# Cached pages laid out two rows to a partition, keys copied first in sample attention, and three small moves in the convolution stage

## The chip, the cores and the metric

The program runs on one core of a Trainium2 chip. The metric is the device time of one execution in microseconds (us). A core has TensorE (PE: matmuls, with its weight loads shown apart as PEld), VectorE (DVE), ScalarE (ACT), GpSimd (POOL) and SyncE (SP), each with its own instruction stream. They share the on-chip memory (here mostly one large tile called arena, 128 partitions) and PE's accumulators (psum). Transfers between the chip's outer memory and arena are issued by an engine, here nearly all by SP and some by ACT, and carried by 16 DMA engines. Engines wait for one another on semaphores.

## What is computed

A two-layer decoder step over 512 prompt tokens and 8 samples of 4 tokens, width 1024, all in float32. Layer 0 mixes tokens with a convolution module of width 31; layer 1 with stick-breaking attention; after each stands a mixture of 32 experts. Cut to what matters here:

```python
def conv_module(x, hist, ...):
    a = x @ w_pw1 + b_pw1
    u = a[..., :D_MODEL] * sigmoid(a[..., D_MODEL:])
    full = concatenate([hist, u], axis=1)           # its last 30 rows are an output
    c = depthwise_conv(full, w_dw) + b_dw           # width 31
    c = silu(layernorm(c, ln_g, ln_b))
    return c @ w_pw2 + b_pw2, full[:, -30:]

def sb_sample(x, cache_k, cache_v, page_table, w_qkv, w_o, bias):
    q, k, v = qkv_proj(x, w_qkv)
    k_past = cache_k[page_table].reshape(B, 512, N_HEADS, HEAD_DIM)   # 4 pages of 128 rows per sample
    v_past = cache_v[page_table].reshape(B, 512, N_HEADS, HEAD_DIM)
    z = einsum(q, concat(k_past, k)) * HEAD_DIM**-0.5 + bias
    # A[t,s] = sigmoid(z_ts) * prod over s<j<t of (1 - sigmoid(z_tj)), strictly causal
    return (A @ concat(v_past, v)) @ w_o, k, v

def hier_moe(x, ...):     # coarse top-1 group, then top-2 of its 8 experts, 32 experts in all
    h = silu(x @ w_gate) * (x @ w_up);  y = (h * comb) @ w_down
```

## The kernel before, in words

The program is a row of stages: `stage_conv` (start-up, first norm, convolution layer), `stage_ffn` for layer 0, a norm, `stage_qkv`, `stage_sample_attention`, `stage_prompt_attention`, the output projection, `stage_ffn` for layer 1 and the final norm. The order of work on every engine is written out by hand, and each stage begins when all engines have left the one before it.

**Start-up (in `stage_conv`).** SP issues the loads of x: four blocks of 128 rows (L1352) and the 32 sample rows (L1353). It waits until all have landed and then issues the weights of the convolution, with the convolution's history `state_conv` between them (L1357: 120 partitions, two pieces of 4 KB each). ACT issues seven small loads of vectors into `rows` (L1550 to L1555); the first brings the 31 rows of `conv_w_dw`, 4 KB each. All seven count on one semaphore, `s_vec`. PE normalizes and turns block 0 (L1481), waits for all seven, turns the vectors (L1487), and turns the other blocks. Its first projection (L1444) needs all five blocks.

**End of the convolution (in `stage_conv`).** The eight channel tiles `C[:, ct]` are summed and squared (`squares`, L1579) on the way to the layer norm's statistics (`statistics`, L1470). Behind the last taps PE transposes the state rows that go out (L1509, L1510), and then takes the last statistics. ACT copies those rows out of psum (L1595, four copies) before the last `squares`. DVE works out mean and variance (L1729 to L1737), PE spreads them over the partitions (L1517), and DVE centres and scales four groups of tokens, all eight channel tiles of a group in one instruction (L1746, L1748). ACT applies Silu tile by tile (L1603), and PE multiplies (L1532). SP waits for the state copies, stores them, and then issues the first expert weights.

**Sample attention (`stage_sample_attention`).** Samples go in four pairs. A sample has four cached pages of keys and four of values, each 128 rows of 4 KB (512 KB). `load_pages` brings four pages of one sample in a loop on SP, one transfer for each: row r of the page goes to partition r. There is room for one pair of keys and one pair of values, so later pairs are loaded when the space is free: keys of the next pair when the old ones have been transposed (semaphore t), values when the products of the pair before have been made (semaphore av). The first two loads of keys and of values are issued already in `stage_qkv`.

For a pair, PE transposes the keys in 16 chunks (`keys_turned`, L785, four transposes of 128x128 for each chunk, into three psum banks in turn), ACT and DVE copy the chunks to `KS` (`keys_out`, L868 on DVE, L876 on ACT; `by_act` says who takes which), PE makes the scores (L799, L803), DVE and ACT the weights A (L952 to L967), PE transposes A (`weights_turned`, L812) and multiplies with the values (L826, L828). PE puts the transposes of the next pair between these. Ahead of the first pair, DVE clears two tiles (L935, L936), copies the queries (L915) and reduces the identity into small selectors (L939 to L943); POOL makes a mask (L763 to L769), which PE transposes (L842) and DVE copies (L946, L947).

## Time and profile before

| | us |
|---|---|
| median of 3 runs (1409.66 to 1414.42) | 1414.32 |
| the profiled execution | 1413.4 |
| its span, first to last instruction | 1411.6 |

| stretch of the span | us | PE busy | DMA share |
|---|---|---|---|
| 0 to 28, start-up | 28.0 | 14.29 | 0.66 |
| 28 to 200, convolution | 172.0 | 170.83 | 0.27 |
| 330 to 560, experts of layer 0 | 230.0 | 194.20 | 0.94 |
| 700 to 800, end of the projections | 100.0 | 94.77 | 0.28 |
| 800 to 860, sample attention | 60.0 | 44.52 | 0.72 |
| 860 to 950, sample, then prompt attention | 90.0 | 67.14 | 0.55 |

Two kinds of view are used. The timeline lists an engine's work in order, similar neighbours merged, with the idle time ahead of each row and what ended it. The windows give each engine's busy time in a stretch, the clock that TensorE was granted there (1.00 is full speed) and what the DMA engines did. Times are counted from the start of the span.

### The profile page before, as it was taken

How to read it: one execution, taken by the hardware profiler on the slowest of the kernel's cores; microseconds unless marked ns; L12 is line 12 of the kernel's file. 1: busy time of each engine (PE TensorE's matmuls, PEld its weight loads, DVE VectorE, ACT ScalarE, POOL GpSimd, SP SyncE). 2: the span in 40 equal slices, each digit the busy share in tenths (PEclk: the TensorE clock that was granted, in tenths of full speed). 3: DMA queues.
4: the chain of work that ended last, by engine and by line, in shares of the span. 5: the costliest groups of instructions: out<-in, count | busy, mean ns of one | idle time of the engine just before them, and what ended most of it. 6: DMA issues, size and time to landing. Idle time of an engine off the chain costs nothing. (4 is left out here: it accounts for less than half of the span.)

```text
span 1411.6 us, 15794 instructions
## 1 busy us (share of the span) xinstructions
PE 1165.0 (83%) x6078; PEld 677.9 (48%) x6078; DVE 527.0 (37%) x962; ACT 263.5 (19%) x485; POOL 126.6 (9%) x204
## 2 busy tenths in 40 slices
PE   6999997959988778199999875699999499888780
PEld 5776663533433332178888653255545343333320
DVE  2799984142322221400110352166611533222215
ACT  3111126210000000200100142056612100000002
POOL 1300010001111110000000100022300011111100
PEclk9999998979999999589999998789999699999995
DMA  7415007049999993532524177450061599999935
GB/s 212 82 31 176 3 1 319 35 148 418 419 420 421 421 421 154 193 120 92 207 102 145 55 243 276 143 172 0 0 283 64 192 416 419 420 421 420 417 122 206
DMA packets 97953, 310.89 MB, mean 220 GB/s; under 512 B 22194, under 2 KB 52658, under 8 KB 73288
## 3 DMA queue, kind: packets, MB, share of 16 engines
q1 hardware_dynamic: 87366, 287.41, 52.9%
q0 software_dynamic: 9216, 17.85, 3.3%
q10 hardware_dynamic: 1298, 4.62, 0.9%
q8 instruction: 50, 0.82, 0.2%
q14 instruction: 23, 0.19, 0.0%
HBM read 295.56 MB, written 29.02 MB: 230 GB/s over the span
## 5 line engine op out<-in xcount | busy, mean ns | idle before, releaser
L1866 PE MATMUL psum<-arena 128*64 128x512 f32 x1024 | 229.9, 601 | 3.2 <-DVE arena L2127 3.2
L1880 PE MATMUL psum<-arena 128*64 128x512 f32 x512 | 145.3, 719 | 66.8 <-DMA arena<-moe_w_down 62.9
L1866 PEld LDWEIGHTS psum<-arena 128*64 128x64 f32 x1024 | 81.1, 139 | 145.9 <-issue 141.9
L1444 PE MATMUL psum<-arena 128*128 128x272 f32 x512 | 121.0, 398 | 1.6 <-DVE arena L1654 1.0
L584 PE MATMUL psum<-arena 128*128 128x272 f32 x512 | 120.7, 399 | 1.0 <-PEq L384 1.0
L1706 DVE SCALAR_TENSOR_TENSOR arena<-arena,vec 128x512 f32<-128x512 f32 x169 | 113.3, 746 | 0.0
L1880 PEld LDWEIGHTS psum<-arena 128*64 128x64 f32 x512 | 45.1, 163 | 141.9 <-issue 136.4
L584 PEld LDWEIGHTS psum<-arena 128*128 128x128 f32 x512 | 99.0, 194 | 22.3 <-issue 1.4
L1444 PEld LDWEIGHTS psum<-arena 128*128 128x128 f32 x512 | 97.7, 192 | 23.6 <-issue 2.9
L2156 DVE TENSOR_TENSOR arena<-arena,psum 128x256 f32<-128x256 f32 x32 | 13.5, 421 | 217.1 <-ACT arena L2056 217.1
L2170 DVE COPY arena<-psum 128x512 f32<-128x512 f32 x32 | 22.1, 692 | 133.8 <-PE psum L1880 133.8
L2060 ACT ACTIVATE arena<-psum 128x512 f32<-128x512 f32 x32 | 19.1, 598 | 254.0 <-PE psum L1880 254.0
L1532 PE MATMUL psum<-arena 128*128 128x512 f32 x128 | 58.7, 614 | 3.3 <-ACT arena L1603 3.3
L1200 PE MATMUL psum<-arena 128*128 128x512 f32 x128 | 56.4, 595 | 2.0 <-PEq L146 2.0
L600 PE MATMUL psum<-arena 128*128 128x256 f32 x256 | 57.0, 380 | 0.0
L1458 PE MATMUL psum<-arena 128*128 128x512 f32 x126 | 55.5, 592 | 0.0
L2056 ACT ACTIVATE arena<-psum 128x256 f32<-128x256 f32 x32 | 12.3, 384 | 230.6 <-PE psum L1866 230.6
L1897 POOL DMA_INDIRECT rows_out<-arena x32 | 32.2, 1006 | 251.9 <-DVE arena L2170 251.9
L1893 POOL DMA_INDIRECT arena<-rows_in,arena x32 | 33.3, 1039 | 208.1 <-PE psum L1859 180.2
L600 PEld LDWEIGHTS psum<-arena 128*128 128x128 f32 x256 | 47.9, 190 | 6.3
L1147 POOL TENSOR_SCALAR_AFFINE_SELECT arena<-arena 128x128 f32<-128x128 f32 (+1 forms) x96 | 31.1, 349 | 201.2 <-DVE arena L1133 182.1
L785 PE MATMUL psum<-ident,arena 128*128 128x128 f32 x256 | 38.1, 302 | 12.6 <-DVE arena L868 5.6
(268 smaller groups left out, 1335.1 us busy)
## 6 DMA issues: line engine op xcount, KB each, us to landing
arena<-moe_w_gate SPq DMA_DIRECT2D x64, 1024.0 KB, 22.6
arena<-moe_w_up SPq DMA_DIRECT2D x64, 1024.0 KB, 28.4
arena<-moe_w_down SPq DMA_DIRECT2D x64, 1024.0 KB, 27.5
arena<-cache_k SPq DMA_DIRECT2D x32, 512.0 KB, 4.7
arena<-cache_v SPq DMA_DIRECT2D x32, 512.0 KB, 4.7
arena<-sb_w_qkv SPq DMA_DIRECT2D x12, 1024.0 KB, 6.0
arena<-conv_w_pw SPq DMA_DIRECT2D x16, 512.0 KB, 5.5
arena<-rows_out SPq DMA_DIRECT2D x16, 512.0 KB, 6.3
```

The source lines that it names most:

```text
L584: last = mm(K.ps[bank + n][:, 0:HALF], w[:, k, h * P:(h + 1) * P], HT[:, k, n * HALF:(n + 1) * HALF], start=(k == 0), stop=(k == KT - 1))
L600: last = mm(out[:, 0:CW], HT[:, k, b * P:(b + 1) * P], w[:, k, :], start=(k == 0), stop=(k == KT - 1))
L785: last_t = nc.tensor.transpose(K.ps[TB[i % 3]][:, g * P:(g + 1) * P], kp[u][:, g, k * P:(k + 1) * P], K.ident[:])
L1200: last = nc.tensor.matmul(K.ps[4 + i % 4][:], OT[:, k, b * P:(b + 1) * P], K.wo[:, k, n * 512:(n + 1) * 512], start=(k == 0), stop=(k == K ...
L1444: last = mm(K.ps[2 * h + n][:, 0:HALF], K.c_w[ct % 3][:, k, h, :], HT[:, k, n * HALF:(n + 1) * HALF], start=(k == 0), stop=(k == KT - 1))
L1458: last = mm(taps(ct)[:], diag[ct % 2][:, j, :], stream(ct, j), start=(j == 0), stop=(j == n - 1))
L1532: last = mm(K.ps[4 + i % 4][:], C[:, k, b, 0:P], K.w2[:, k, n * 512:(n + 1) * 512], start=(k == 0), stop=(k == KT - 1))
L1706: last = v.scalar_tensor_tensor(out=y, in0=x, scalar=wj, in1=y, op0=ALU.mult, op1=ALU.add)
L1866: last = mm(out[half[q], :].rearrange("t (m f) -> t m f", m=2), xe[:, k, half[q]], w[:, :, k, :], start=(k == 0), stop=(k == KT - 1))
L1880: last = mm(K.ps[4 + n][half[q], :], hT[:, j, half[q]], w[:, j, n * 512:(n + 1) * 512], start=(j == 0), stop=(j == NJ - 1))
L1893: return nc.gpsimd.indirect_dma_start(xr, None, K.hn_dram, bass.IndirectOffsetOnAxis(ap=idx[:, g, 0:1], axis=0), bounds_check=TOK - 1, oob ...
L1897: return nc.gpsimd.indirect_dma_start(K.y_dram, bass.IndirectOffsetOnAxis(ap=idx[:, g, 1:2], axis=0), y, None, bounds_check=2 * TOK - 1, o ...
```

## The change

It has six parts.

1. `load_pages`: two neighbouring rows of a page now share a partition. Page 2g goes to partitions 0 to 63 and page 2g+1 to partitions 64 to 127, 8 KB to each. The loop runs twice and issues two transfers each time. The bytes and the number of transfers stay. The order of the rows is put right when a chunk of keys is copied (`keys_out` now reads psum in pairs that lie 128 elements apart), and when A is transposed (every second column of A).
2. Sample attention starts with copies of keys: DVE's `keys` are put between the clearing, the queries and the reductions, and ACT takes 9 of the first pair's 16 chunks, where it took 8.
3. The mask is used later: PE transposes it behind the first scores, DVE copies it behind L952, and POOL starts it when 8 chunks have been transposed.
4. The 31 rows of `conv_w_dw` are loaded as 16 and 15.
5. The last `squares` stands ahead of the copies of the state rows.
6. Token group 0 is centred and scaled in two halves of four channel tiles, and ACT starts Silu behind the first half.

```diff
-    pages = K.region(base, NPG, D)
+    half = P // 2
+    pages = K.region(base, 2, 2 * D)
-    src = K.d["cache_" + name][0].rearrange("n r h c -> n r (h c)")
-    with sp.Fori(seq * NPG, seq * NPG + NPG) as g:
-        page = sp.value_load(K.ptab[0:1, bass.ds(g, 1)], ...)
-        sp.dma_start(pages[:, bass.ds(g - seq * NPG, 1), :]..., src[page]).then_inc(sem, 16)
+    src = K.d["cache_" + name][0].rearrange("n (r a) h c -> n r (a h c)", a=2)
+    with sp.Fori(0, 2) as g:
+        for h in range(2):
+            page = sp.value_load(K.ptab[0:1, bass.ds(g * 2 + (seq * NPG + h), 1)], ...)
+            sp.dma_start(pages[half * h:half * (h + 1), bass.ds(g, 1), :]..., src[page]).then_inc(sem, 16)
...
-        return m % 2 == 1 if p == 0 else m in (2, 3, 4, 5, 7, 9, 11, 13, 15)
+        return m % 5 in (1, 3, 4) if p == 0 else m in (2, 3, 4, 5, 7, 9, 11, 13, 15)
...
+            pool.wait_ge(s["t"], KT)
             g.memset(maskT, 1.0).then_inc(s["mask"], 1)
...
-                    nc.tensor.transpose(K.ps[7][:, g * P:(g + 1) * P], A[:, g * P:(g + 1) * P], K.ident[:])
+                    nc.tensor.transpose(K.ps[7][:, g * P:(g + 1) * P], A[:, 2 * P * (g // 2) + g % 2:2 * P * (g // 2 + 1):2], K.ident[:])
...
-                    copy(KS[u][:, k, :], K.ps[TB[i % 3]][:])...
+                    copy(KS[u][:, k, :].rearrange("p (g j a) -> p g j a", g=2, a=2), K.ps[TB[i % 3]].rearrange("p (g a j) -> p g j a", g=2, a=2))...
...
-            act.dma_start(rows[V_DW:V_DW + W], d["conv_w_dw"][0]).then_inc(s_vec, 16)
+            act.dma_start(rows[V_DW:V_DW + 16], d["conv_w_dw"][0, 0:16]).then_inc(s_vec, 16)
+            act.dma_start(rows[V_DW + 16:V_DW + W], d["conv_w_dw"][0, 16:W]).then_inc(s_vec, 16)
...
+            squares(KT - 1)
             act.wait_ge(s["turned"], 1)
             for q in range(4):
...
-            squares(KT - 1)
...
-            for g in range(4):
+            for g, k0, k1 in ((0, 0, 4), (0, 4, KT), (1, 0, KT), (2, 0, KT), (3, 0, KT)):
```

DVE, from its entry into sample attention to the first pair's L952. Before (copies of keys are `COPY arena<-psum 128x512`):

```order
359 L935 MEMSET arena 128x512
360 L936 MEMSET arena 128x512
361 L915 COPY arena<-arena 64x2x4x4 x4
362 L939 TENSOR_REDUCE arena<-ident 128x8
363 L940 TENSOR_REDUCE arena<-ident 128x16
364 L941 TENSOR_REDUCE arena<-ident 128x16
365 L942 TENSOR_TENSOR arena<-arena,sbb 128x16
366 L943 TENSOR_REDUCE arena<-arena 128x1
367 L868 COPY arena<-psum 128x512 x8
368 L946 COPY arena<-psum 128x128
369 L947 TENSOR_SCALAR arena<-arena 128x128
370 L952 TENSOR_SCALAR arena<-psum,arena 128x544
```

The same place in the changed kernel, on the same engine:

```order
361 L873 COPY arena<-psum 128x512 x2
362 L941 MEMSET arena 128x512
363 L942 MEMSET arena 128x512
364 L873 COPY arena<-psum 128x512 x2
365 L920 COPY arena<-arena 64x2x4x4 x4
366 L873 COPY arena<-psum 128x512
367 L947 TENSOR_REDUCE arena<-ident 128x8
368 L948 TENSOR_REDUCE arena<-ident 128x16
369 L949 TENSOR_REDUCE arena<-ident 128x16
370 L950 TENSOR_TENSOR arena<-arena,sbb 128x16
371 L951 TENSOR_REDUCE arena<-arena 128x1
372 L873 COPY arena<-psum 128x512 x2
```

Seven copies are left to DVE, five of them ahead of the reductions. The two instructions on the mask left this place: they now follow the first instruction on the scores.

SP, one of the page loops in the qkv stage (all page loops have this body). Before, a loop of four rounds:

```order
141 L492 ISA
142 L493 TENSOR_LOAD ptab
143 L493 ISA x2
144 L494 ISA
145 L494 REGISTER_ALU
146 L494 DMA arena<-cache_k 128x1024
147 L492 REGISTER_ALU
148 L492 COMPARE_AND_BRANCH
```

The changed kernel, a loop of two rounds, on SP too:

```order
146 L494 ISA
147 L496 TENSOR_LOAD ptab
148 L496 ISA x2
149 L497 ISA
150 L497 DMA arena<-cache_k 64x2048
151 L496 ISA
152 L496 TENSOR_LOAD ptab
153 L496 ISA x2
154 L497 ISA
155 L497 DMA arena<-cache_k 64x2048
156 L494 REGISTER_ALU
157 L494 COMPARE_AND_BRANCH
```

A transfer now fills 64 partitions with 2048 elements each, where it filled 128 with 1024, and the branch comes once for two transfers.

## Rows read from the trace of the kernel before

**Rows 1.** A window: stretch, length; busy PE PEld DVE ACT POOL; clock, DMA share, GB/s.

```profile
28.00:200.00 172.00, 170.83 (x729) 121.72 (x730) 152.31 (x249) 28.68 (x80) 20.83 (x15) 0.99 0.27 74
```

**Rows 2.** Timeline of PE at the start: start, us, engine, line, what [idle before].

```profile
9.59 3.75 PE L1481 MATMUL psum<-scale_diagonal,X 128*128 128x128 f32 x16 [9.59 <-DVE scale_diagonal L1633]
15.97 1.07 PE L1487 MATMUL psum<-ident,arena 40*128 40x40 f32 x8 [2.62 <-DMA arena<-conv_ln_b]
```

**Rows 3.** Timeline of ACT at the start; a window there (columns as rows 1).

```profile
7.45 1.06 ACT L1560 ACTIVATE arena<-X 128x1024 f32<-128x1024 f32 x1 [2.67 <-DMA X<-x_prompt]
...
10.00:16.00 6.00, 3.38 (x17) 3.08 (x16) 0.00 (x0) 3.75 (x7) 0.00 (x0) 1.00 0.06 23
```

**Rows 4.** Timelines at the end of the convolution: PE, then ACT, then DVE.

```profile
214.44 0.67 PE L1470 MATMUL psum<-arena,ones 128*32 128x136 f32 x16 [2.75 <-ACT arena L1579]
...
222.44 23.12 PE L1532 MATMUL psum<-arena 128*128 128x512 f32 x48 [3.31 <-ACT arena L1603]
...
211.73 2.02 ACT L1595 ACTIVATE arena<-psum 30x512 f32<-30x512 f32 x4 [11.97 <-PE psum L1510]
...
209.27 0.69 DVE L1670 TENSOR_TENSOR arena<-arena,psum 128x512 f32<-128x512 f32 x1 [3.13 <-PE psum L1458]
...
219.14 1.29 DVE L1746 TENSOR_TENSOR arena<-arena,psum 128x1088 f32<-128x1088 f32 x1 [1.36 <-PE psum L1517]
```

**Rows 5.** Timelines at the start of sample attention: PE, then DVE.

```profile
792.66 1.50 PE L785 MATMUL psum<-ident,arena 128*128 128x128 f32 x12 [0.80 <-PEq L530]
798.59 8.70 PE L785 MATMUL psum<-ident,arena 128*128 128x128 f32 x52 [4.43 <-DVE arena L868]
...
808.03 3.64 PE L799 MATMUL psum<-arena 128*32 128x512 f32 x32 [0.37 <-ACT arena L876]
...
793.86 2.75 DVE L915 COPY arena<-arena 64x32 f32<-64x32 f32 x4
```

**Rows 6.** Timeline of SP in sample attention: page loads issued, in four windows.

```profile
804.15 0.36 SPq L494 DMA_DIRECT2D arena<-cache_k  x1
...
831.28 5.08 SPq L494 DMA_DIRECT2D arena<-cache_k  x4
837.62 12.57 SPq L494 DMA_DIRECT2D arena<-cache_v  x8
...
863.31 5.12 SPq L494 DMA_DIRECT2D arena<-cache_k  x4
869.66 11.47 SPq L494 DMA_DIRECT2D arena<-cache_v  x8
...
893.02 11.46 SPq L494 DMA_DIRECT2D arena<-cache_v  x8
```

**Rows 7.** Timeline of PE in sample attention: what waited for pages.

```profile
819.74 0.66 PE L785 MATMUL psum<-ident,arena 128*128 128x128 f32 x4 [0.34 <-DMA arena<-cache_k]
...
854.81 5.45 PE L826 MATMUL psum<-arena 128*32 128x512 f32 x32 [9.69 <-DMA arena<-cache_v]
...
885.51 5.46 PE L826 MATMUL psum<-arena 128*32 128x512 f32 x32 [8.37 <-DMA arena<-cache_v]
...
908.96 5.68 PE L826 MATMUL psum<-arena 128*32 128x512 f32 x32 [3.56 <-DMA arena<-cache_v]
```

**Rows 8.** The line of the page loads, L494: time from issue to landing.

```profile
DMA to landing us min/median/max: 3.4/4.7/6.6
```

**Rows 9.** Windows: `state_conv` under way, the half-tile copies L1015, experts' weights (columns as rows 1).

```profile
21.00:25.00 4.00, 4.00 (x33) 4.00 (x32) 2.62 (x4) 0.32 (x1) 0.00 (x0) 1.00 1.05 228
936.00:940.00 4.00, 3.83 (x14) 1.84 (x13) 3.25 (x6) 2.04 (x4) 1.89 (x6) 1.00 1.10 296
400.00:404.00 4.00, 4.00 (x18) 1.43 (x16) 0.69 (x1) 0.60 (x1) 0.25 (x1) 0.86 1.01 422
```

**Rows 10.** Groups of instructions by line: copies out of psum.

```profile
L868 DVE COPY arena<-psum 128x512 f32<-128x512 f32 x29 | 19.5, 689 | 12.7 <-PE psum L785 12.7
L931 DVE COPY arena<-psum 128x32 f32<-128x32 f32 x8 | 1.2, 186 | 2.8 <-PE psum L835 2.8
```

More of the change, by code:

```diff
@@ L487, in load_pages @@
 def load_pages(K, sp, seq, base, name, sem):
-    pages = K.region(base, NPG, D)
+    half = P // 2
+    pages = K.region(base, 2, 2 * D)
     npool = K.d["cache_k"].shape[1]
-    src = K.d["cache_" + name][0].rearrange("n r h c -> n r (h c)")
-    with sp.Fori(seq * NPG, seq * NPG + NPG) as g:
-        page = sp.value_load(K.ptab[0:1, bass.ds(g, 1)], min_val=0, max_val=npool - 1)
-        sp.dma_start(pages[:, bass.ds(g - seq * NPG, 1), :].rearrange("p a c -> p (a c)"), src[page]).then_inc(sem, 16)
+    src = K.d["cache_" + name][0].rearrange("n (r a) h c -> n r (a h c)", a=2)
+    with sp.Fori(0, 2) as g:
+        for h in range(2):
+            page = sp.value_load(K.ptab[0:1, bass.ds(g * 2 + (seq * NPG + h), 1)], min_val=0, max_val=npool - 1)
+            sp.dma_start(pages[half * h:half * (h + 1), bass.ds(g, 1), :].rearrange("p a c -> p (a c)"), src[page]).then_inc(sem, 16)
 def stage_qkv(K):
@@ L839, in _ @@
             keys_turned(0, 0, NCH)
-            pe.wait_ge(s["mask"], 3)
-            for p in range(PAIRS):
-                last = nc.tensor.transpose(K.ps[7][:, p * NS:(p + 1) * NS], maskT[:, 2 * p:2 * p + 2, :].rearrange("k s r -> k (s r)"), K.ident[0:NS, 0:NS])
-            last.then_inc(s["maskT"], 1)
             for p in range(PAIRS):
@@ L847, in _ @@
                 if p == 0:
-                    pe.wait_ge(s["ready"], 1)
+                    pe.wait_ge(s["mask"], 3)
+                    for q in range(PAIRS):
+                        last = nc.tensor.transpose(K.ps[7][:, q * NS:(q + 1) * NS], maskT[:, 2 * q:2 * q + 2, :].rearrange("k s r -> k (s r)"), K.ident[0:NS, 0:NS])
+                    last.then_inc(s["maskT"], 1)
                 if more:
@@ L867, in keys_out @@
                     eng.wait_ge(s["t"], i + 1)
[L868 removed]
+                    copy(KS[u][:, k, :].rearrange("p (g j a) -> p g j a", g=2, a=2), K.ps[TB[i % 3]].rearrange("p (g a j) -> p g j a", g=2, a=2)).then_inc(s["ka" if on_act else "kd"], 1)
         @block.scalar
@@ L933, in heads_out @@
                 last.then_inc(s["o"], 1)
+            keys(0, 0, 3)
             v.memset(qb[0], 0.0)
             do(v.memset(qb[1], 0.0))
+            keys(0, 3, 8)
             queries(0)
+            keys(0, 8, 11)
             ident = K.ident[:]
@@ L943, in _ @@
             do(v.tensor_reduce(bcol, hot_h, AX.X, ALU.add))
-            keys(0, 0, NCH)
-            dve.wait_ge(s["maskT"], 1)
-            do(v.tensor_copy(m01.rearrange("p s k -> p (s k)"), K.ps[7][:, 0:PAIRS * NS]))
-            do(v.tensor_scalar(neg, m01, -1.0, -NEG, ALU.add, ALU.mult))
-            dve.sem_inc(s["ready"], 1)
+            keys(0, 11, NCH)
             for p in range(PAIRS):
@@ L952, in _ @@
                 v.tensor_scalar(lo, z, bcol, SOFT, ALU.add, ALU.min).then_inc(s["c"], 1)
+                if p == 0:
+                    dve.wait_ge(s["maskT"], 1)
+                    do(v.tensor_copy(m01.rearrange("p s k -> p (s k)"), K.ps[7][:, 0:PAIRS * NS]))
+                    do(v.tensor_scalar(neg, m01, -1.0, -NEG, ALU.add, ALU.mult))
+                    dve.sem_inc(s["ready"], 1)
                 if more:
@@ L1600, in _ @@
             for g in range(4):
-                act.wait_ge(s["scaled"], g + 1)
+                act.wait_ge(s["scaled"], g + 2 if g else 1)
                 for k in range(KT):
+                    if g == 0 and k == 4:
+                        act.wait_ge(s["scaled"], 2)
                     a.activation(C[:, k, g, :], C[:, k, g, :], ACT.Silu, bias=vec[:, k, V_LNB:V_LNB + 1], scale=vec[:, k, V_LNG:V_LNG + 1]).then_inc(s["act"], 1)
```

21 lines of the change are left out of this document (12 added, 9 removed).

## The prediction, made before the changed kernel had run

> **What bounds the kernel now.** I read the windows first, to see which engine is full in which stage, then the timelines around each place that the change touches, and last the idle time ahead of each PE row there. In the convolution PE is busy for 170.83 of 172.0 us [rows 1], so what comes earlier at its start comes earlier at its end. In the experts of layer 0 the DMA engines are busy for 0.94 of the time (the table above); their loads start behind the stages before, so a shift passes through them too. I take every shift as passed on to the end.
>
> Start-up is a chain: x lands, ACT squares it, PE turns block 0, waits for the vectors, turns them, turns the rest. The end of the convolution is a chain of small steps with PE idle between them. Sample attention begins with a wait of PE for DVE, and is then bound by SP's page loads: PE waits 9.69, 8.37 and 3.56 us for pages of values [rows 7]. A page costs SP (11.46 - 0.36) / 7 = 1.59 us from one issue to the next [rows 6]. Issue, not the DMA engines, sets that pace: 0.524 MB in 1.59 us are 330 GB/s, and experts' weights come at 422 [rows 9].
>
> **Start-up (part 4), -3.7 us.** PE waits 2.62 us for the vectors ahead of 15.97 [rows 2]. From 10 to 16 us the DMA engines show a share of 0.06 at 23 GB/s [rows 3]: one of sixteen works, the others are done. The only transfer there with a row count that sixteen or fifteen don't share evenly is the one of 31 rows. So it sits on one engine and takes turns with that engine's part of x, and x lands late too. With 16 and 15 rows each engine carries at most two more rows. Then (a) the 2.62 us go, and (b) block 0, whose part on that engine was doubled (8 rows of 4 KB among 16), lands 8 x 4 KB / 26 GB/s = 1.2 us before 7.45; 26 is 422 / 16. I take 1.1. In all -3.7. Next is PE itself, turning four blocks; the squares of ACT (1.06 us each) and the convolution's weights, which SP issues some 5 us sooner, stay ahead of it. The added issue costs ACT about 0.3 us while it waits for x. Bounds: -2.6, if x doesn't come sooner, and -4.5.
>
> **End of the convolution (parts 5, 6), -3.9 us.** The last channel tile is summed at 209.27 + 0.69 = 209.96, but ACT squares it only behind the copies of the state rows (2.02 us from 211.73), and PE waits 2.75 us for that [rows 4]. Squared at 210.7, it is there before PE's transposes end at 211.7, and the 2.75 us go. The copies then run under PE's statistics and DVE's mean and variance, whose next request to ACT comes at about 213.7, as the copies end: cost 0 to 0.1. I take -2.7. The expert loads behind the stores keep their time of day; PE needs them a hundred us later. For part 6, two instructions of 1.29 us stand ahead of the first Silu [rows 4]. Halves cost about 0.72 us each (1.29 less a half of 1088 elements, at (689 - 186) / (512 - 32) = 1.05 ns each [rows 10]), so Silu starts 2.6 - 1.45 = 1.15 us sooner, and so does PE, which follows tile by tile. DVE pays 0.3 us more in all, hidden under the eight Silus of the group. Together -3.9; bounds -2.7 (part 6 gives nothing) and -6 (PE's idle time shrinks and its clock with it recovers sooner).
>
> **Sample attention, its start (parts 2, 3).** PE stalls 4.43 us, because DVE copies no chunk until its own preparations are done; the scores start at 808.03 [rows 5]. With the new order, walking through the 16 chunks (PE 0.44 us each, four transposes of some 0.11 by the row of twelve in 1.50; DVE 0.69, ACT somewhat less; three banks), the eighth chunk is transposed at 796.5. POOL then starts on the mask. The queries took 2.75 us beside POOL before [rows 5] and meet it again, so DVE is free only at about 800.5, and the last copy ends at 804.4: scores 3.5 us sooner, SP's first page load at 797.3 in place of 804.15 [rows 6]. PE needs pages of the next pair right behind the scores and, for its second half, all eight at 819.74 [rows 7]. The mask's steps fall where DVE and PE wait for ACT. If only DVE's own chain were left, this start would give -5.5 at the first turning of A.
>
> **Sample attention, its page loads (part 1).** A transfer now fills 64 partitions. What does that do to its rate? Two rows are near. The convolution's history goes to 120 partitions, eight neighbouring ones to a DMA engine; in its window all 16 engines are busy (share 1.05) at 228 GB/s, where weights for 128 partitions get 422 [rows 9]. So engines that write to neighbouring partitions get in each other's way. The other row: copies within arena of 64 partitions at a time, two to one half and two to the other, reach 296 GB/s once many are queued [rows 9]. A page load is nearest to the first: outer memory to arena, pieces of 4 KB or more, queued one or two deep. I take 228: 0.524 MB / 228 GB/s = **2.30 us** a page, more than SP's 1.59 (some 1.45 with half the branches). The DMA engines take SP's place as the bound.
>
> The Trainium skill speaks against this part too: SBUF — State Buffer, under Door 1: The DMA port swizzle, says that a transfer to partitions 0 to 63 reaches 8 of 16 ports, 27.2 GB/s each, and adds that two transfers to the two halves hardly gain on one. By it a page takes 2.41 us and the estimate of the total is 1427. The history's row agrees in kind; no row of before shows a page at 64 partitions.
>
> The sum by bursts. A burst of N pages takes 2.3 + 2.30 N: the fixed part is the shortest landing, 3.4 us [rows 8], less one page's own 1.3 at 400 GB/s, and 0.2 until PE runs.
> - First eight pages of keys: 797.3 + 2.3 + 18.4 = 818.0, against 819.74: -1.7.
> - Four of keys and eight of values: 29.9, against 854.81 - 831.28 = 23.5: +6.4.
> - The same again: 29.9, against 885.51 - 863.31 = 22.2: +7.7.
> - Eight of values: 20.7, against 908.96 - 893.02 = 15.9: +4.8 [rows 6, 7].
>
> Together +17.2. The pages loaded during the qkv stage have over 5 us to spare each.
>
> **Unknown small costs.** Copies of keys now read psum in pairs 128 elements apart. DVE's 512 contiguous ones take 0.69 us; 32 elements in runs of four take 0.186, which is no more than the contiguous rate gives [rows 10]. I take 0; at double the time, DVE's seven first copies would add up to 4.8 us to the start, and later ones hide under the waits for pages. A's transposes with every second column: 0, at most 1.
>
> **Sum.** 1413.4 (the profiled execution, 0.9 under the median) - 3.7 - 3.9 + 17.2 = 1423.0.
>
> **Rivals.**
> 1. *Forecast, slower: pages at 2.15 to 2.5 us.* At 211 GB/s, half of 422, a page takes 2.48 and the four bursts give -0.1 + 8.6 + 9.9 + 6.2 = +24.6: 1430. At 2.15 it is 1417. The point from which the page loads eat the other gains is +7.6 us in the bursts, which is 2.06 us a page.
> 2. *The halves overlap.* While some engines write to one half, others are ahead on the other, as in the copies at 296 GB/s: 1.77 us a page. Bursts -5.5, 0, +1.3, +0.6: 1402. For it: that row. Against it: those copies had a long queue behind a large load, and page loads start from an empty one.
> 3. *Full rate.* Nothing is lost with 64 partitions, and the shorter loop gives 1.31 to 1.45 us a page: bursts -5.5 and 32 pages x -0.14 to -0.28, so 1396 or 1391. Against it: the history's row.
> 4. *Slower still: strided psum reads.* The forecast and up to 5 us: 1428. It decides if a copy takes over 1.0 us.
> 5. *The small moves do nothing:* x isn't late because of the 31 rows, or the gain returns as a later wait. The forecast with 3 to 4 us more, 1427.
>
> **Chances.** Forecast 0.52, overlap 0.17, full rate 0.13, strided reads 0.08, small moves idle 0.10. The time is the forecast's, 1423. The range goes from 1394 (most of full rate) to 1432; the forecast's own is 1417 to 1430. This kernel's measurement tells about 0.5% (7 us) from no change. Faster by more: rivals 2 and 3, less the part of 2 that ends above 1407, 0.27. Within: that part and the lower end of the forecast, 0.18. Slower: 0.55.
>
> **What would show it.** Page loads: from issue to landing well over 4.7 us and rising within a burst, DMA share near 1 at 210 to 240 GB/s in sample attention, PE's waits for cache_v over 12 us, where it was 9.69. Overlap would show 290 GB/s; full rate a landing under 4.7. Start-up: no PE wait for conv_ln_b, PE's first projection (L1453) 3.7 us sooner, no stretch at 23 GB/s. End of the convolution: no wait of 2.75 for the squares, and the first Silu 3.9 us sooner on top of the shift. Start of the attention: PE's 4.43 gone, scores 3.5 us sooner. What would make it wrong: above all a page rate away from 228 GB/s.

## The result, and the profile after

| | before | after |
|---|---|---|
| median, runs side by side | 1413.05 us (4 runs) | 1426.09 us (4 runs, 1423.59 to 1427.12) |
| ratio to before, 95% interval | | 1.0093, 1.0069 to 1.0118 |
| the profiled execution | 1413.4 | 1425.24 |
| its span | 1411.6 | 1423.4 |

The change is slower by 0.93%, 13.0 us. The forecast was 1423.0 us with a range of 1394 to 1432. The sum behind it came to +9.6 us. Its terms missed in opposite directions, so part of the agreement is luck: the page loads cost more than forecast, and the small moves gave more.

| stretch of the span after | us | PE busy | DMA share |
|---|---|---|---|
| 0 to 28, start-up | 28.0 | 18.94 | 0.87 |
| 28 to 200, convolution | 172.0 | 169.82 | 0.24 |
| 800 to 860, sample attention | 60.0 | 36.55 | 0.92 |
| 860 to 950, sample, then prompt attention | 90.0 | 52.59 | 0.67 |

Follow the offset between the two traces along the program. PE's first projection starts 6.95 us sooner than before, the first product behind the layer norm 8.6 us sooner, and the first turning of keys (L789) at 781.87, 10.8 us sooner than 792.66 [rows 5]. Then, inside sample attention, the lead turns into a lag: the third multiplication with values starts at 923.45, where it was 908.96 [rows 7]. The stage lost 10.8 + 14.5 = 25.3 us. (The 10.8 are uncertain by some 2.5 us, see Scatter below.) At the end of the span the lag is 11.8.

**Start-up.** The timeline of PE (start, us, engine, line, what, idle before), to set beside [rows 2]:

```profile
7.44 3.75 PE L1490 MATMUL psum<-scale_diagonal,X 128*128 128x128 f32 x16 [7.44 <-DVE scale_diagonal L1645]
11.12 0.73 PE L1496 MATMUL psum<-ident,arena 40*128 40x40 f32 x8
12.95 7.71 PE L1490 MATMUL psum<-scale_diagonal,X 128*128 128x128 f32 x64 [1.10 <-DVE scale_diagonal L1645]
```

and that of ACT, beside [rows 3]:

```profile
5.30 1.06 ACT L1570 ACTIVATE arena<-X 128x1024 f32<-128x1024 f32 x1
```

x is squared at 5.30 where it was 7.45, and no row waits for `conv_ln_b`. The window from 10 to 16 us now moves 141 GB/s, where it moved 23: the stretch in which one engine of sixteen worked is gone.

**Convolution.** Where DVE meets POOL, the timelines of DVE and of POOL:

```profile
38.98 1.69 DVE L1714 TENSOR_SCALAR arena<-arena,vec 128x512 f32<-128x512 f32 x1
...
28.77 11.60 POOL L1429 TENSOR_TENSOR X<-X,arena 128x1024 f32<-128x1024 f32 x5 [24.95 <-DMA arena<-conv_b_pw]
```

DVE's first tap took 1.69 us, because DVE reached it 6.9 us sooner while POOL's additions on X moved by only 3.9 and lasted until 40.4. Before, the additions ended at 44.3 and the same tap started at 45.92 and took 0.55.

**End of the convolution.** Timelines of PE, ACT and DVE, beside [rows 4]:

```profile
207.49 0.67 PE L1479 MATMUL psum<-arena,ones 128*32 128x136 f32 x16
...
213.83 16.76 PE L1541 MATMUL psum<-arena 128*128 128x512 f32 x32 [2.17 <-ACT arena L1615]
...
205.87 0.66 ACT L1589 ACTIVATE arena<-arena 128x544 f32<-128x544 f32 x1 [10.24 <-DVE arena L1682]
207.60 2.02 ACT L1606 ACTIVATE arena<-psum 30x512 f32<-30x512 f32 x4 [1.08 <-PE psum L1519]
...
211.67 0.72 DVE L1759 TENSOR_TENSOR arena<-arena,psum 128x544 f32<-128x544 f32 x1 [0.81 <-PE psum L1526]
212.43 0.72 DVE L1762 TENSOR_TENSOR arena<-arena,psum 128x544 f32<-128x544 f32 x1
```

PE's spreading of mean and variance, before and after:

```profile
217.84 1.29 PE L1517 MATMUL psum<-arena,ones 1*128 1x272 f32 x8 [2.73 <-DVE arena L1737]
...
210.91 0.74 PE L1526 MATMUL psum<-arena,ones 1*128 1x272 f32 x8 [2.75 <-DVE arena L1749]
```

The last squares (205.87) now stand ahead of the copies of the state rows (207.60), PE takes its last statistics without a wait, and the halves of group 0 cost 0.72 us each. From DVE's last sum (205.15, 4.12 us sooner than before) to PE's first product the lead grows to 8.61: this place gave 4.5 us.

**Sample attention, its start.** PE, then DVE and POOL, beside [rows 5]:

```profile
786.05 2.46 PE L789 MATMUL psum<-ident,arena 128*128 128x128 f32 x20 [0.27 <-DVE arena L873]
790.61 1.09 PE L789 MATMUL psum<-ident,arena 128*128 128x128 f32 x8 [2.09 <-DVE arena L873]
...
794.25 6.33 PE L803 MATMUL psum<-arena 128*32 128x512 f32 x32 [0.87 <-DVE arena L873]
...
786.42 3.40 DVE L920 COPY arena<-arena 64x32 f32<-64x32 f32 x4
...
786.43 1.64 POOL L770 TENSOR_SCALAR_AFFINE_SELECT arena<-arena 32x512 f32<-32x512 f32 x1
```

The wait of 4.43 us is gone; waits of 0.27, 2.09 and others are in its place. The scores start 12.4 us behind the first turning, where it was 15.4. The copies of the queries met POOL's mask, as forecast, and took 3.40 us.

**Sample attention, its pages.** Timelines of SP (page loads issued), then of PE (what waited for them), beside [rows 6, 7]:

```profile
820.73 4.89 SPq L497 DMA_DIRECT2D arena<-cache_k  x4
826.75 10.89 SPq L497 DMA_DIRECT2D arena<-cache_v  x8
862.21 5.04 SPq L497 DMA_DIRECT2D arena<-cache_k  x4
...
901.70 10.89 SPq L497 DMA_DIRECT2D arena<-cache_v  x8
...
809.14 1.24 PE L789 MATMUL psum<-ident,arena 128*128 128x128 f32 x8 [3.38 <-DMA arena<-cache_k]
...
853.55 5.70 PE L832 MATMUL psum<-arena 128*32 128x512 f32 x32 [15.58 <-DMA arena<-cache_v]
...
893.56 6.17 PE L832 MATMUL psum<-arena 128*32 128x512 f32 x32 [13.16 <-DMA arena<-cache_v]
...
923.45 6.58 PE L832 MATMUL psum<-arena 128*32 128x512 f32 x32 [9.29 <-DMA arena<-cache_v]
```

The line of the page loads (issue to landing, beside [rows 8]), and two windows (stretch, length; busy PE PEld DVE ACT POOL; clock, DMA share, GB/s):

```profile
DMA to landing us min/median/max: 5.0/8.5/18.7
...
821.00:853.00 32.00, 12.90 (x125) 9.47 (x117) 8.33 (x16) 6.82 (x13) 0.00 (x0) 0.75 0.99 215
...
845.00:853.00 8.00, 0.00 (x0) 0.00 (x0) 0.00 (x0) 0.00 (x0) 0.00 (x0) 0.50 1.00 215
```

SP issues a page every (10.89 - 0.50) / 7 = 1.48 us, but the landings reach 18.7 us. In the second window nothing computes: every engine waits for pages, all 16 DMA engines are busy, and 215 GB/s arrive, 13.4 for each engine. Waits for cache_v add up to 38.0 us, where they were 21.6.

### The profile page after: what moved, and what is told of

Read it like the earlier page. It is cut to its first block and busy times, and to the rows that moved or that the text cites. A ratio compares the mean times of both kernels' runs of the same rounds, so it can differ in the third digit from the quotient of the medians.

```text
span 1423.4 us, 15679 instructions
## 1 busy us (share of the span) xinstructions
PE 1167.2 (82%) x6078; PEld 678.1 (48%) x6078; DVE 528.0 (37%) x963; ACT 263.8 (19%) x486; POOL 124.9 (9%) x204
## 5 line engine op out<-in xcount | busy, mean ns | idle before, releaser
L2170 DVE TENSOR_TENSOR arena<-arena,psum 128x256 f32<-128x256 f32 x32 | 13.5, 421 | 217.5 <-ACT arena L2070 217.5
L832 PE MATMUL psum<-arena 128*32 128x512 f32 x128 | 22.1, 852 | 38.0 <-DMA arena<-cache_v 38.0
L789 PE MATMUL psum<-ident,arena 128*128 128x128 f32 x256 | 37.3, 299 | 16.8 <-DMA arena<-cache_k 11.8
## 6 DMA issues: line engine op xcount, KB each, us to landing
arena<-moe_w_down SPq DMA_DIRECT2D x64, 1024.0 KB, 27.1
```

The source lines that it names most:

```text
L789: last_t = nc.tensor.transpose(K.ps[TB[i % 3]][:, g * P:(g + 1) * P], kp[u][:, g, k * P:(k + 1) * P], K.ident[:])
```

## The experiments

In all, before ran beside each set: 1411.92, 1411.49, 1410.10 and 1411.21 us. Single executions of it lay between 1403 and 1417, so effects under 3 us need the trace.

**1. Which part costs?** The changed kernel with part 1 undone (`e1_rows_back`), and the kernel before with part 1 alone (`e2_pages_alone`). The edit, in the one direction and in the other:

```diff
-    pages = K.region(base, 2, 2 * D)
-            sp.dma_start(pages[half * h:half * (h + 1), ...], src[page])       # 64 partitions x 8 KB
+    pages = K.region(base, NPG, D)
+        sp.dma_start(pages[:, ...], src[page])                                # 128 partitions x 4 KB
```

> The changed kernel with its part 1 undone: a page is again loaded as 128 rows to 128 partitions, and the copies of keys and the transposes of A read without steps. All else as changed. Theory: the page loads at 64 partitions cost the whole loss. Then the earlier start of sample attention (10.8 us in the trace of the changed kernel) stays, its first pair gives up to 5.5 more, and the kernel takes about 1397 us (1392 to 1402), with PE's waits for values back at 9 to 10 us and a landing of 4.7 us. Rival: the loss comes from the new order of keys, mask and selectors, or from the order of the layout's reads on PE; then it stays at 1415 or more.

> The kernel before with part 1 of the change alone (two rows to a partition, with the stepped reads that go with it). Theory: a page takes 2.40 us, as the last burst of the changed kernel shows (eight values from 901.70 to 923.45). First eight pages of keys 804.15 + 2.3 + 19.2 against 819.74: +5.9; the two bursts of twelve about +8 to +9 each; the last of eight +6. Together +29, so about 1442 us (1437 to 1447). Rival: pages cost only in company with the new order; then within 10 us of 1413.

With the rows back: 1399.94 us, ratio 0.992 (0.9894 to 0.9947). With part 1 alone: 1439.9, ratio 1.020 (1.0183 to 1.0218). So part 1 costs 26.2 us on top of the others (24.4 by the two ratios) and 28.0 alone, and the other five parts together gain 12.0. A measure inside one trace, from the first turning of keys to the third multiplication with values, agrees within some 3 us: 112.7 us with the rows back and 141.6 in the changed kernel (28.9 more), 116.3 before and 147.6 with part 1 alone (31.3 more). With the rows back, the line of the page loads and PE's longest wait are again close to those of before:

```profile
DMA to landing us min/median/max: 3.4/4.8/6.6
...
839.18 5.99 PE L829 MATMUL psum<-arena 128*32 128x512 f32 x32 [10.15 <-DMA arena<-cache_v]
```

**2. The size of a piece, or the partitions that a transfer reaches?** Part 1 changed both: 8 KB pieces for 4 KB ones, 64 partitions for 128. Three kernels take them apart, each an edit of the changed kernel. (A fourth, `e3_two_pieces`, with rows r and r + 64 on a partition, gave no time.) `e5_all_partitions`: 8 KB pieces to all 128 partitions, two pages in one transfer of 1 MB, taken in the order of the pool (the page table is left out, so it says nothing of other page numbers):

```diff
-            sp.dma_start(pages[half * h:half * (h + 1), bass.ds(g, 1), :]..., src[page])
+        at = P * (2 * seq + g)
+        sp.dma_start(pages[:, g:g + 1, :]..., rows[at:at + P])
```

> The changed kernel with pieces of 8 KB, but over all 128 partitions: one transfer brings two pages (1 MB), twice for a sample. The pages are taken in the order of the pool and not by the page table, since one transfer can't bring two pages from different places; everything computed from them is as in the changed kernel, on other pages. Issues on SP are half as many. Theory (64 partitions set the rate): 8 KB pieces run at about 400 GB/s, two pages in 2.6 us; the bursts of 12 pages take about 18 us where the changed kernel needs 31 to 33, the one of 8 about 13 where it needs 22, and the kernel takes 1380 to 1392 us. Rival (8 KB pieces from pages are slow): over 1410 us.

`e3b_two_pieces`: still 64 partitions, but 8 KB as two pieces of 4 KB that lie apart:

```diff
-    pages = K.region(base, 2, 2 * D)
+    pages = K.region(base, 2, 2, D)
-            sp.dma_start(pages[half * h:half * (h + 1), bass.ds(g, 1), :]..., src[page])
+            sp.dma_start(pages[half * h:half * (h + 1), :, bass.ds(g, 1), :]..., src[page].rearrange("r (a c) -> r a c", a=2))
```

> The changed kernel, but each partition gets its 8 KB of a page as two pieces of 4 KB that lie apart in the arena (still 64 partitions to a transfer, the same bytes and the same number of transfers). Theory, that 64 partitions to a transfer is what halves the rate: 1426 us as the changed kernel (1421 to 1431), packets of 4 KB that take about 300 ns each, landings 5.0/8.5 us and more, pages at about 220 GB/s. Rival, that packets of 8 KB are what is slow: landings of 3.4 to 5 us again and a time of 1397 to 1404, that of the changed kernel with its rows put back.

`e11_every_second`: still 64 partitions to a transfer and 8 KB to each, but the even ones or the odd ones. The keys of a pair of pages are left in a mixed order, so the work is the same and the numbers it computes aren't:

```diff
-            sp.dma_start(pages[half * h:half * (h + 1), ...], src[page])
+            sp.dma_start(pages[h:h + P - 1:2, ...], src[page])
```

> The changed kernel, but page 2g fills the even partitions and page 2g+1 the odd ones, 8 KB to each, where the changed kernel fills the lower and the upper 64. The order of the keys inside a pair of pages is left mixed, so the samples' attention gives other numbers; the work is the same. Theory, that what counts is which part of the partitions a transfer reaches: spread over all 128 it gets close to full rate again, landings of 3.4 to 5 us, and 1397 to 1404 us. Rival, that any transfer with 64 rows of 8 KB is slow: landings of 5.0/8.5 us and 1426 us.

The stage is the time from the first turning of keys to the third multiplication with values in the profiled execution.

| kernel | pieces, partitions | us | ratio | interval | stage, us |
|---|---|---|---|---|---|
| changed | 8 KB, lower or upper 64 | 1426.09 | 1.0093 | 1.0069 to 1.0118 | 141.6 |
| `e3b_two_pieces` | 4 KB, lower or upper 64 | 1429.21 | 1.0106 | 1.0076 to 1.0136 | 142.0 |
| `e11_every_second` | 8 KB, every second | 1395.1 | 0.9891 | 0.9864 to 0.9918 | 115.1 |
| `e5_all_partitions` | 8 KB, all 128, half the issues | 1386.25 | 0.9820 | 0.9803 to 0.9837 | 99.3 |
| `e1_rows_back` | 4 KB, all 128 | 1399.94 | 0.9920 | 0.9894 to 0.9947 | 112.7 |

The landings of `e3b_two_pieces`, and a window:

```profile
DMA to landing us min/median/max: 5.0/8.8/17.6
...
820.00:850.00 30.00, 16.36 (x153) 11.46 (x149) 9.94 (x20) 7.30 (x14) 0.00 (x0) 0.87 0.87 188
```

The landings of `e11_every_second`, PE's second wait for values, and a window:

```profile
DMA to landing us min/median/max: 3.7/5.1/6.8
...
876.60 5.93 PE L832 MATMUL psum<-arena 128*32 128x512 f32 x32 [8.29 <-DMA arena<-cache_v]
...
830.00:840.00 10.00, 4.98 (x39) 3.94 (x37) 5.15 (x9) 4.33 (x9) 0.00 (x0) 1.00 0.97 346
```

With pieces of 4 KB the busy engines still move 188 / 0.87 / 16 = 13.5 GB/s each, so 8 KB pieces aren't what is slow. With the same 64 rows of 8 KB on every second partition they move 346 / 0.97 / 16 = 22.3 each, and the loss is gone. What decides is which partitions a transfer reaches. (SP issues a page every 1.48 us, which is 354 GB/s, so the 346 may be SP's limit and not that of the partitions.) It also clears the copies in pairs out of psum and A's stepped transposes: `e11_every_second` has both, and its median is no higher than that of `e1_rows_back`, which has neither (its stage is 2.4 us longer, as much as two traces of the same code can differ).

**3. Does the order within a sample matter?** The two halves alternate in the changed kernel; `e4_half_by_half` issues both lower pages first:

```diff
-    with sp.Fori(0, 2) as g:
-        for h in range(2):
+    for h in range(2):
+        with sp.Fori(0, 2) as g:
```

> The changed kernel, but the two pages of a sample that fill partitions 0 to 63 are issued first and the two that fill 64 to 127 behind them, where the changed kernel alternates. Theory: the two halves hardly gain on one another even when they alternate, so the order matters little: 1426 to 1432 us. Rival, that alternating already buys some overlap: a page then takes well over 2.4 us here (up to 2.9, at half of what 32 more pages each lose, so 1436 us or more).

Measured 1427.58 us, ratio 1.0109 (1.0082 to 1.0136), the changed kernel's within its interval. The stage takes 145.9 us where it took 141.6, so alternation may be worth up to 4 us over the 40 pages of the four bursts, 0.1 us a page; the overlap of the rival, 0.5 us a page and more, is out. Its landings and a window:

```profile
DMA to landing us min/median/max: 4.9/8.6/17.5
...
820.00:850.00 30.00, 13.30 (x126) 9.36 (x125) 8.62 (x18) 6.71 (x13) 0.00 (x0) 0.82 0.96 207
```

**4. Is SP's issue what bounds the full-rate version?** First `e7_clear_of_pool`: the version with the rows back and two moves that take DVE's small work out of POOL's way.

```diff
-            keys(0, 3, 8)
             queries(0)
+            keys(0, 3, 8)
...
-            load_conv_weights(K, sp, 1)
             sp.dma_start(K.b2, d["conv_b_pw2"].partition_broadcast(P))
+            load_conv_weights(K, sp, 1)
```

> The changed kernel with its rows put back (1400 us when it ran), and two moves: SP issues the weights of the second projection ahead of the last convolution weights, and in sample attention the queries are copied ahead of the first keys on DVE, clear of POOL's masks. Theory, that POOL's work beside DVE's small instructions costs 1.1 us at the first tap and about 2 us at the queries: the first tap takes under 0.8 us where it took 1.69, the queries take under 1 us where they took 3.4, scores 2 to 3 us sooner, and 1395 to 1398 in all. Rival, that only their order changes and another wait takes their place: 1399 to 1401.

1394.79 us, ratio 0.9869 (0.9848 to 0.9889), against 0.9920 without the moves. Two rows of DVE:

```profile
39.13 0.55 DVE L1711 TENSOR_SCALAR arena<-arena,vec 128x512 f32<-128x512 f32 x1
...
786.54 0.54 DVE L917 COPY arena<-arena 64x32 f32<-64x32 f32 x4
```

The tap took 0.55 us (1.20 with the rows back alone, 1.69 in the changed kernel), the queries 0.54 where they took 3.40. The scores start 10.5 us behind the first turning, where it was 12.2 with the rows back. But of these 1.7 us only 0.6 are left at the third multiplication with values (112.1 for 112.7), and the first product behind the layer norm comes 0.5 us sooner (211.18 for 211.65). So the mechanism is there, and the traces give it 1.1 us. The medians differ by 5.2, with some 3 us of uncertainty on each. The time came out 0.2 us under the expected 1395 to 1398, but the scores gained 1.7 us where 2 to 3 were expected, and the rest of the time has no place in the traces and stays open.

Then `e8_no_loop`, the same with the page loads written out:

```diff
-    with sp.Fori(seq * NPG, seq * NPG + NPG) as g:
-        page = sp.value_load(K.ptab[0:1, bass.ds(g, 1)], ...)
+    for g in range(NPG):
+        page = sp.value_load(K.ptab[0:1, seq * NPG + g:seq * NPG + g + 1], ...)
```

> The version with the rows back and the two moves clear of POOL (1394.8 us when it ran), and its page loads written out: no loop on SP, 32 page numbers read at fixed places, 128 partitions to a transfer. Theory, that with rows of 128 partitions SP's pace of issue is what the bursts wait for: the pace falls from 1.59 to about 1.35 us a page, which over the 28 pages of the four bursts gives 5 to 7 us: 1388 to 1391, and PE's waits for cache_v fall from 9.7, 8.4 and 3.6 us to about 7, 5.5 and 2. Rival, that the DMA engines set the pace already: the pace from issue to issue falls, landings grow by as much, and the time stays within 2 us of 1395.

1382.84 us, ratio 0.9815 (0.9789 to 0.9841): 12 us less than with the loop, twice what was expected. Eight issues on SP, and PE's first wait for values:

```profile
814.39 8.33 SPq L494 DMA_DIRECT2D arena<-cache_v  x8
...
829.68 5.63 PE L830 MATMUL psum<-arena 128*32 128x512 f32 x32 [5.54 <-DMA arena<-cache_v]
```

From the first turning to the third multiplication with values it takes 100.1 us, 12.0 less than with the loop: all of the gain is in this stage. The pace is (8.33 - 0.33) / 7 = 1.14 us, not the 1.35 that I had estimated: the loop cost 0.45 us a page. The expectation also counted 28 pages in the four bursts, which hold 40. Issue alone would give 40 x 0.45 = 18 us, and 12 came. PE's three waits for cache_v are 5.54, 4.91 and 1.31. 0.524 MB in 1.14 us would be 460 GB/s, more than the 422 of [rows 9], and the median landing rises to 5.5 us, from 4.6 with the loop (`e7_clear_of_pool`). So it is likely that the DMA engines now set the pace. This is the lowest median of all that ran, and every part of the computation stands.

**5. The small moves, one by one,** each put alone on the kernel before. `e6_vectors_alone`:

```diff
-            act.dma_start(rows[V_DW:V_DW + W], d["conv_w_dw"][0])
+            act.dma_start(rows[V_DW:V_DW + 16], d["conv_w_dw"][0, 0:16])
+            act.dma_start(rows[V_DW + 16:V_DW + W], d["conv_w_dw"][0, 16:W])
```

> The kernel before with one edit: the 31 rows of conv_w_dw are loaded as 16 and 15. Theory, that the load of 31 rows delays both the vectors and x: the first projection starts 6.5 to 7.2 us sooner than at 28.1, and some 3 us of it are given back in the convolution, because POOL's additions on X now run beside the first tap of DVE and because TensorE is granted less clock for a while; so 1407 to 1409 against 1412 (ratio 0.996 to 0.998). Rival, that the gain passes through in full: 1405 (0.995). Rival, that the early start came from the other edits: the first projection stays within 1 us of 28.1 and the time within 1 us of before.

1406.81 us, ratio 0.9954 (0.9936 to 0.9972). PE's timeline:

```profile
7.38 3.75 PE L1481 MATMUL psum<-scale_diagonal,X 128*128 128x128 f32 x16 [7.38 <-DVE scale_diagonal L1634]
...
13.23 9.44 PE L1481 MATMUL psum<-scale_diagonal,X 128*128 128x128 f32 x64 [1.10 <-DVE scale_diagonal L1634]
23.19 16.62 PE L1444 MATMUL psum<-arena 128*128 128x272 f32 x64 [0.52 <-DVE arena L1644]
```

The projection starts at 23.19, 4.94 us sooner, not 6.5 to 7.2: I had the cause of the last 2 us wrong. They lie in the 64 transposes ahead, which take 9.44 us here as before (9.46), 7.71 in the changed kernel and five others with its code there, and 9.14 to 10.46 in three more with that code. Windows of this kernel, of the changed one, of `e2_pages_alone` and of the kernel before:

```profile
16.00:19.00 3.00, 3.00 (x23) 2.92 (x23) 1.70 (x4) 1.05 (x1) 0.00 (x0) 1.00 1.08 240
...
16.00:19.00 3.00, 3.00 (x27) 2.77 (x25) 2.33 (x7) 1.55 (x2) 0.00 (x0) 1.00 1.12 257
...
19.00:22.00 3.00, 3.00 (x16) 3.00 (x16) 0.61 (x4) 2.33 (x5) 0.00 (x0) 0.50 1.17 291
...
19.00:22.00 3.00, 3.00 (x16) 3.00 (x16) 0.61 (x4) 2.31 (x5) 0.00 (x0) 1.00 1.18 298
```

At a granted clock of 0.50, the lower level of 1.2 GHz, PE makes 16 transposes in 3 us (`e2_pages_alone`); the changed kernel makes 27. The kernel before has the same 16 although its row prints 1.00, so this early the printed clock can't be relied on. By these counts PE runs at the upper level from 13 us on in the changed kernel (27 from 13 to 16 us as well), and here only from somewhere between 16 and 19. What sets that moment isn't shown; with the same code it differs from kernel to kernel. So 4.9 us belong to the load (2.2 from x, 2.6 from the wait), and the rest to when PE's clock rises.

DVE's first tap takes 0.55 us here, since DVE arrives at 40.99, behind POOL. Nothing of the gain is given back in the convolution: the first product behind the layer norm comes at 217.51, 4.93 us before 222.44, so the 3 us that I expected to lose there weren't lost. The interval of the ratio holds both the expected 0.996 to 0.997 and the 0.995 of a gain passed on in full, and doesn't decide between them.

`e9_conv_end_alone`, parts 5 and 6:

```diff
+            squares(KT - 1)
             act.wait_ge(s["turned"], 1)
...
-            squares(KT - 1)
...
-            for g in range(4):
+            for g, k0, k1 in ((0, 0, 4), (0, 4, KT), (1, 0, KT), (2, 0, KT), (3, 0, KT)):
```

> The kernel before with two edits: the last squares stand ahead of the copies of the state rows, and token group 0 is scaled in two halves. Theory: no wait for the squares (2.75 us) and Silu 1.5 to 1.8 us sooner behind it, 4.0 to 4.5 us in all at PE's first product behind the layer norm, and 1407 to 1408 against 1411.5 (ratio 0.997). Rival, that part of it comes back: within 2 us of before. A third possibility: the time falls by 6 us or more, because PE idles less there and its clock is granted sooner.

1410.4 us, ratio 0.9989 (0.9966 to 1.0012): inconclusive at the end. At the place itself, PE's row:

```profile
217.67 17.72 PE L1532 MATMUL psum<-arena 128*128 128x512 f32 x34 [2.17 <-ACT arena L1605]
```

It stood at 222.44, and the projections had started 0.3 us sooner in this execution, so the place gives 4.5 us, as in the changed kernel. Whether they reach the end is not shown by this run.

`e10_attention_alone`, parts 2 and 3:

```diff
+            keys(0, 0, 3)
             ...                                 # clearing
+            keys(0, 3, 8)
             queries(0)
+            keys(0, 8, 11)
             ...                                 # reductions
-            keys(0, 0, NCH)
-            ...                                 # mask
+            keys(0, 11, NCH)
```

> The kernel before with two edits: the first keys are copied ahead of DVE's preparations, and the mask is used later; page loads as before. Theory: scores start 10.5 to 12.2 us behind the first transpose of keys where it was 15.4, so 3 to 5 us sooner, and 1.5 to 3.5 us of that reach the end, because PE then meets SP's first eight pages of keys earlier: 1408 to 1410. Rival, that all of it is absorbed by the waits for pages: 1411 to 1412.

1408.85 us, ratio 0.9995 (0.9978 to 1.0012): no difference that was measured. PE's rows at the start:

```profile
790.10 3.91 PE L786 MATMUL psum<-ident,arena 128*128 128x128 f32 x32 [0.80 <-PEq L530]
...
802.76 5.61 PE L800 MATMUL psum<-arena 128*32 128x512 f32 x32 [0.88 <-DVE arena L870]
```

The scores start 12.7 us behind the first turning (15.4 before, 10.5 to 12.2 expected), and the third multiplication with values 114.6 us behind it (116.3 before). So 2.7 us at the start are 1.7 behind the page loads: a part is absorbed by the waits for pages.

**6. Is the row that the forecast leaned on the same thing?** The forecast took 228 GB/s from `state_conv`, 120 partitions in one transfer. But 120 neighbouring partitions are nearly all of them, while the page loads reach one half. `e12_history_rows` is `e8_no_loop` with that load in two:

```diff
-            sp.dma_start(K.c_hist[0:DB // 2 * HIST], d["state_conv"][0]...)
+            sp.dma_start(K.c_hist[:, 0, :], hist[0:P])
+            sp.dma_start(K.c_hist[0:NHR, 1, :], hist[NHR:2 * NHR])
```

> The version without a loop (1382.8 us when it ran), with state_conv loaded as two transfers in place of one of 120 partitions: the first piece of 4 KB goes to all 128 partitions (eight of them unused), the second to 120. It asks whether the row that the forecast was built on shows the same thing as the page loads: there 120 partitions came at 228 GB/s and each 4 KB packet took about 308 ns, where 159 is usual. Theory, that sixteen engines must each have eight neighbouring partitions of their own (128 in all) to run at full rate: the first piece comes at 350 GB/s or more (0.52 MB in 1.3 to 1.5 us), the second at 200 to 230 GB/s again. Rival, that something else beside state_conv halves it (its source, or the transfers queued around it): both pieces come at 200 to 230 GB/s. The time stays 1381 to 1386 us either way.

1386.32 us (1377.75 to 1389.75), ratio 0.9835 (0.9792 to 0.9878). Three windows of 1 us, the first within the piece of 128 partitions, the last two within that of 120 (from 18 to 19 us, with 328 GB/s, one piece follows the other), and then one of `e8_no_loop`, where a single transfer to 120 partitions brings the same rows:

```profile
17.00:18.00 1.00, 1.00 (x12) 1.00 (x11) 1.00 (x2) 0.52 (x1) 0.00 (x0) 1.00 0.98 381
...
19.00:20.00 1.00, 1.00 (x12) 1.00 (x11) 0.94 (x1) 0.00 (x0) 0.00 (x0) 1.00 0.96 234
20.00:21.00 1.00, 0.58 (x6) 0.47 (x5) 0.39 (x1) 0.00 (x0) 0.00 (x0) 0.99 1.00 261
...
17.00:18.00 1.00, 1.00 (x10) 1.00 (x11) 1.00 (x1) 0.50 (x1) 0.00 (x0) 1.00 1.06 229
```

The same source, the same 4 KB pieces, all engines busy: 381 GB/s to 128 partitions, 234 to 261 to 120, a little above the expected 200 to 230. In `e8_no_loop` all 240 rows come at the lower rate (229, then 211 to 242 until 22 us), so it isn't the source rows. At these rates the 0.524 MB of 128 rows take 1.4 us, the 0.492 MB of 120 take 2.0.

## Why the prediction was right where it was, and where it wasn't

**Page loads, +17.2 forecast, 24 to 28 measured. Right in kind, too small in size.** The step "I take 228" held: pages at 64 partitions keep all DMA engines busy at about half rate, and SP is no longer the bound. Two bursts of equal start give the page: (31.35 - 21.75) / 4 = 2.40 us against the 2.30 taken, and a fixed part of 21.75 - 8 x 2.40 = 2.55 against 2.3.

| burst | before | forecast | measured |
|---|---|---|---|
| first eight keys (from the first turning) | 27.1 | -1.7 | 27.3: +0.2 |
| four keys, eight values | 23.5 | +6.4 | 853.55 - 820.73 = 32.8: +9.3 |
| the same again | 22.2 | +7.7 | 893.56 - 862.21 = 31.35: +9.15 |
| eight values | 15.9 | +4.8 | 923.45 - 901.70 = 21.75: +5.8 |

That is +24.4 against +17.2. The step mis-sized is the cost of a page, with the fixed part of a burst: the dearer page explains 0.10 x (8 + 12 + 12 + 8) = 4.0 us of the 7.2, the fixed part 4 x 0.25 = 1.0, and the rest is mostly the first long burst, which took 1.5 us more than its twin. (Rival 1's sum at 2.48 us a page has -0.1 for the first burst; by its own terms it is -0.3, and the time stays 1430.)

The Trainium skill, SBUF — State Buffer, Door 1: The DMA port swizzle, puts transfers that reach 8 of 16 ports at 8 x 27.2 = 218 GB/s; an estimate worked out from that figure is 2.41 us a page. The measured 2.40 agrees, and so do the half rate of either order of the halves (1427.58) and the return to full rate on every second partition (1395.1), which again touches all ports. The row of `state_conv` it doesn't explain, since 120 partitions reach all sixteen ports by its table. The Trainium skill, DMA: Bandwidth & Descriptors, The descriptor swizzle, says that in a transfer to 128 partitions each engine writes one port of its own. A division that loses this for 120 rows would fit 381 against 234 to 261 GB/s, but no run here shows which engine wrote which partition.

So the analogy that carried the forecast was close in its number and untested in its reason: 120 neighbouring partitions and 64 miss full rate by about the same factor, and no run shows that they do so for the same reason. As far as these runs go, that 228 came so near to 215 to 218 was luck.

**Start-up, -3.7 forecast, -4.9 measured by `e6_vectors_alone`.** The step that failed in size is (b). x came 2.15 us sooner (7.45 to 5.30), where 1.2 were worked out from eight rows of 4 KB at 26 GB/s. The load of 31 rows on one engine delayed x by nearly twice its doubled part. (a) held: the wait of 2.62 is gone. Of the further 2.0 us in the changed kernel, see experiment 5. "Stay ahead of it" held. That the shift passes whole through the convolution did not hold in the changed kernel, though it did in `e6_vectors_alone` (4.94 at the projection, 4.93 at the first product behind the layer norm): 6.95 us at the projection are 4.12 at DVE's last sum. Of this loss 1.14 us are the tap beside POOL. The other 1.7 lie at the second projection, 64 matmuls in 16.59 us where they took 14.90; TensorE was granted 0.91 from 53 to 73 us, and 1.00 before the change. That second loss isn't the change's: with the rows back and the same code, the window shows 1.00 (`e11_every_second` has 0.91 again), and the first product behind the layer norm comes at 211.65 where the changed kernel has it at 213.83.

**End of the convolution, -3.9 forecast, -4.5 measured** there, in two kernels. The squares gave their 2.75 as told. Of the other 1.74 us, 0.55 are PE's spreading (1.29 to 0.74 us): before the change it ran at a granted clock of 0.50, and now, seven us sooner, at 1.00, ahead of the fall of the clock. The forecast had the clock only in its bound of -6. That leaves 1.2 us for the halves, for which 1.15 were forecast.

**Start of the attention.** Forecast: scores 3.5 us sooner, the queries beside POOL again, SP's first page load 6.85 sooner. Measured, against the first turning: 3.0, yes (3.40 us), 6.6. But the first eight pages of keys didn't come 1.7 us sooner with it (+0.2): at 2.40 us each they took the gain back.

**The other gains together, -12.0** (`e1_rows_back`), where the terms said -7.6 and something for the attention's start. In the traces this is -4.9, -4.5 (with 0.55 of clock in it) and -1.7 to -3.6. One by one at the end of the program the ratios give -6.5, -1.6 and -0.7, each give or take 3, together -8.8 where the ratio of `e1_rows_back` gives -11.3. These agree within their intervals; the single shares of the last two stay open.

**Small unknowns at 0** held. DVE's copies in pairs take 0.69 us, where [rows 10] has 689 ns:

```profile
782.53 0.69 DVE L873 COPY arena<-psum 128x512 f32<-128x512 f32 x1 [0.98 <-PE psum L789]
```

Rivals 2 (1402) and 3 (1391 to 1396) fell with the 215 GB/s, and 4 with that 0.69. Rival 5 fell with `e6_vectors_alone`.

**Scatter.** The first turning of keys starts at 792.66, 790.51 and 790.10 in three kernels whose code ahead of it is the same but for the page loads, and at 775.5 to 785.4 in nine that share the changed kernel's or nearly. A shift of 2 us read from one trace against another is no finding; 25 are. The 2.7 us that the changed kernel wins back behind the attention are of that size, and I leave them there.

## What to carry to other kernels

Before making pieces larger, look which partitions each transfer reaches: a page on 64 neighbouring partitions brought the rate of all sixteen DMA engines down to 13.4 GB/s each, from 22 or more, the same bytes on every second partition didn't. A few rows short of 128 can be nearly as bad as half of them (120 partitions: 234 to 261 GB/s), so pad to 128 where there is room. And when an issuing engine sets the pace, shorten its loop (0.45 us a page here, 12 us in all) before touching the shape of the transfer.

## What the runs showed that I had not expected

- 120 partitions load at 234 to 261 GB/s and 128 at 381, the same rows from the same source in pieces of the same size.
- 64 even partitions load at 346 GB/s or more where the lower or upper 64 load at 215.
- Small DVE instructions beside POOL's slow by a factor of three to six: the four copies of queries 3.40 us against 0.54, a tap of 512 elements 1.69 against 0.55. The tap met POOL only because DVE had become earlier; the queries had met it before the change as well (2.75 us).
- A load of 31 rows held up another queue's load of x by 2.15 us, though it is 124 KB.
- PE's transposes at start-up take 7.71 us or 9.14 to 10.46 with the same code, by when its clock rises.
- The loop on SP (branch and computed address) costs 0.45 us a round: 1.59 against 1.14 us from issue to issue.
